# Moving dense products, softmax scores and a gate eviction in the mixer of a two-block transformer kernel

### What does this kernel compute?

```python
def hybrid_mixer(u, w_in, fox_f_bias, gdn_conv_w, gdn_a_log, gdn_dt_bias, gdn_out_norm):
    proj = u @ w_in
    fq, fk, fv, ff, gq, gk, gv, gz, gb, ga = jnp.split(proj, SPLIT_POINTS, axis=-1)
    fox = forgetting_attention(fq..., fk..., fv..., ff + fox_f_bias)
    qkv = causal_conv_silu(jnp.concatenate([gq, gk, gv], axis=-1), gdn_conv_w)
    ...
    o = gated_delta_rule_chunked(q, k, v, g, beta)
    o = rms_norm(o, gdn_out_norm) * jax.nn.silu(gz...)
    return jnp.concatenate([fox, o...], axis=-1)

def forgetting_attention(q, k, v, f_logit):       # per block of 128 queries
    s = jnp.einsum('bhqd,bshd->bhqs', q_blk, k)
    s = s + F_blk[..., None] - F[:, :, None, :]
    s = jnp.where(pos_blk[:, None] >= k_pos[None, :], s, -jnp.inf)
    p = jax.nn.softmax(s, axis=-1)
    return jnp.einsum('bhqs,bshd->bqhd', p, v)

def gated_delta_rule_chunked(q, k, v, g, beta):   # A = I + L, per chunk of 64 tokens
    u = lax.linalg.triangular_solve(A, v_beta, left_side=True, lower=True)
    w = lax.linalg.triangular_solve(A, k_beta * jnp.exp(g)[..., None], left_side=True, lower=True)
    ...
```

### What does the change do?

On TensorE the steps of the second value product (`tokens(values, 1, ...)`, eight in all) are dealt out anew: two follow `updates(1)` ahead of the first scores, one follows the first scores, and one stands behind `updates(2)`. `scores(1, 0)` and `scores(1, 1)` each move up by half a level. The transposes of the first exponentials (`soft_to_keys(0, ...)`) move from behind level 4 to behind `products(3)`, and the first gate rows and the last gate rows move back. VectorE takes the second scores half a level earlier. ScalarE evicts the first gate rows (a Silu) behind the exponentials of the second query tile instead of the first.

```diff
-            tokens(values, 1, 0, 3)
+            tokens(values, 1, 0, 2)
 ...
             wait(pool_set, OF_KEYS)
             products(1)
-            tokens(values, 1, 3, 5)
+            tokens(values, 1, 2, 4)
             updates(1)
+            tokens(values, 1, 4, 6)
             wait(gates_set, ROWS_F)
             wait(fox_set, 1)
             scores(0, 0)
+            tokens(values, 1, 6, 7)
 
             products(2)
             wait(qkT_set, OF_Q)
             key_products(qT)
-            tokens(values, 1, 5, DC)
             updates(2)
-            gate = wide[pe.slot()]
-            tokens(gate, 0, 0, 3)
+            tokens(values, 1, 7, DC)
+            scores(1, 0)
 
             products(3)
-            scores(1, 0)
-            updates(3)
-            scores(1, 1)
-            tokens(gate, 0, 3, 5)
-
-            products(4)
-            tokens(gate, 0, 5, 7)
-            updates(4)
-            tokens(gate, 0, 7, DC)
             soft_to_keys(0, 0)
             soft_to_keys(0, 4)
-            last_gate_rows(0, 1)
+            gate = wide[pe.slot()]
+            tokens(gate, 0, 0, 2)
+            updates(3)
+            tokens(gate, 0, 2, 3)
+            scores(1, 1)
+
+            products(4)
+            tokens(gate, 0, 3, 5)
+            updates(4)
+            tokens(gate, 0, 5, DC)
 
             products(5)
             wait(pool_set, OF_QD)
             heads_to_features(qd)
-            last_gate_rows(1, 2)
+            last_gate_rows(0, 1)
             updates(5)
             mem_to_features = MEM["pe_transposes"](pe, to_act)
-            last_gate_rows(2, 3)
+            last_gate_rows(1, 2)
             soft_to_keys(1, 0)
             soft_to_keys(1, 4)
 ...
             soft_to_keys(1, 12)
+            last_gate_rows(2, 3)
             fox_values(0)
 ... (VectorE)
             updates(2)
+            scored(1, 0)
 
             product_copies()
-            scored(1, 0)
+            largest(1, 0)
             updates(3)
-            largest(1, 0)
             scored(1, 1)
 ... (ScalarE)
             for t in range(T):
                 fox_exps(t)
-                if t == 0:
+                if t:
                     b = mine.take()
-                    evict(gz[:, t, :], ps[b][:], ACT.Silu)
+                    evict(gz[:, 0, :], ps[b][:], ACT.Silu)
                     a.eng.sem_inc(gz_set, 1)
```

### Where does the old version spend its time?

How to read it: one execution, slowest core, us unless ns; L and a number is a source line. 1 busy time by engine, 2 the same in 40 slices (tenths; PEclk the granted TensorE clock), 3 DMA queues, 4 the chain that set the end, 5 groups by cost and what they waited for, 6 DMA issues and landing times.

```text
span 1532.5 us, 28180 instructions
## 1 busy us (share of the span) xinstructions
PE 1488.5 (97%) x10916; PEld 1052.7 (69%) x10916; DVE 750.5 (49%) x1259; ACT 560.2 (37%) x917; POOL 133.4 (9%) x116
## 2 busy tenths in 40 slices
PE   8999999999999999999999999999999999999997
PEld 8999978767598799998897855664434344444442
DVE  5555447463573655554699967672221212221223
ACT  5333353024452543333647575132222222222221
POOL 3200010100000000000387400000000000000000
PEclk9999999999999999999999999999999999999999
DMA  9955384210654386544854532569999977987995
GB/s 327 313 168 187 142 280 177 85 57 1 217 182 146 132 304 205 201 137 165 297 203 166 195 108 98 185 262 373 377 410 408 369 276 287 383 319 290 400 363 212
DMA packets 153931, 360.40 MB, mean 235 GB/s; under 512 B 12159, under 2 KB 59471, under 8 KB 147280
## 3 DMA queue, kind: packets, MB, share of 16 engines
q1 hardware_dynamic: 150176, 352.48, 63.1%
q0 software_dynamic: 1792, 3.09, 0.8%
q10 hardware_dynamic: 1840, 3.17, 0.6%
HBM read 583.04 MB, written 2.16 MB: 382 GB/s over the span
## 4 chain that ended last, share of the span: by engine, by line
PE 85%; ACT 4%; DVE 4%; DMA 4%; issue 1%; SPq 1%; ACTq 0%; DVEq 0%
PE bank L703 15%; PE bank L3244 13%; PE bank L662 8%; PE bank L3272 7%; PE bank L2345 6%; PE bank L1115 5%; PE bank L3173 4%; PE bank L3153 4%; PE bank L1931 3%; PE bank L1948 3%; PE bank L2330 2%; PE bank L1429 2%; DMA ring<-in_w_exp_down 2%; PE bank L683 2%; PE bank L1126 2%; ACT arena L2877 1%
## 5 line engine op out<-in xcount | busy, mean ns | idle before, releaser
L776 DVE TENSOR_TENSOR w_low<-ring,w_high 128x2048 fp32r<-128x2048 f32 x60 | 137.3, 2292 | 78.3 <-ACT w_high L741 78.1
L741 ACT ACTIVATE w_high<-ring 128x2048 fp32r<-128x2048 f32 x60 | 114.5, 1912 | 62.9 <-PE bank L662 59.2
L3272 PE MATMUL bank<-ring,arena 128*32 128x512 f32 x768 | 119.4, 608 | 6.5 <-DMA ring<-in_w_exp_down 6.5
L3272 PE MATMUL bank<-arena 128*32 128x512 f32 x256 | 118.7, 608 | 0.0
L3244 PE MATMUL bank<-ring,xT 128*32 128x512 f32 x768 | 113.5, 592 | 2.8 <-DMA ring<-in_w_exp_gu 2.8
L3244 PE MATMUL bank<-ring,xn 128*32 128x512 f32 x768 | 112.8, 592 | 1.3 <-DVE xn L3465 1.3
L3244 PE MATMUL bank<-arena,xT 128*32 128x512 f32 x256 | 113.1, 592 | 0.0
L3244 PE MATMUL bank<-arena,xn 128*32 128x512 f32 x256 | 112.5, 592 | 0.0
L3471 DVE SCALAR_TENSOR_TENSOR arena<-bank,arena 128x256 f32<-128x256 f32 x32 | 15.5, 484 | 196.2 <-ACT arena L3543 196.2
L2570 DVE SCALAR_TENSOR_TENSOR bank<-arena,sm,bank 128x256 f32<-128x256 f32 x232 | 91.1, 482 | 0.0
L2263 POOL TENSOR_TENSOR ring_low<-ring,ring_tail 128x2048 fp32r<-128x2048 f32 x19 | 87.5, 4624 | 30.9 <-ACT ring_tail L610 30.9
(11 more groups left out here) (642 smaller groups left out, 3113.7 us busy)
## 6 DMA issues: line engine op xcount, KB each, us to landing
ring<-in_w_exp_gu SPq DMA_DIRECT2D x256, 512.0 KB
ring<-in_w_exp_down SPq DMA_DIRECT2D x97, 1024.0 KB, 9.2
ring<-in_w_exp_gu SPq DMA_DIRECT2D x66, 1024.0 KB, 6.0
arena<-in_w_exp_gu SPq DMA_DIRECT2D x128, 512.0 KB
arena<-in_w_exp_down SPq DMA_DIRECT2D x32, 1024.0 KB
ring<-in_w_in SPq DMA_DIRECT2D x42, 768.0 KB, 6.1
ring<-in_ffn_w_gate SPq DMA_DIRECT2D x21, 1024.0 KB, 6.5
ring<-in_ffn_w_up SPq DMA_DIRECT2D x21, 1024.0 KB, 9.3
```

What stands on the lines that cost most here:

```text
L741: ac.eng.activation(high[:], raw_piece(s, p), ACT.Copy).then_inc(high_set[p], 1)
L776: v.eng.tensor_tensor(low[:], raw_piece((base + a) % NS, p), high[:].bitcast(F32), ALU.subtract).then_inc(low_set[p], 1)
L3272: ins = mm(ps[6 + n][r, :], hidT[:, j, r], down_of(g, i)[:, j, n * 512:(n + 1) * 512], start=j == 0, stop=j == 1, skip_group_check=True)
```

### How long did it take before?

| | |
|---|---|
| median of 3 runs | 1531.55 us (1529.73 to 1532.14) |
| the profiled execution | 1534.26 us, span 1532.5 us |
| mean granted TensorE clock | 0.992 |
| PE (TensorE matmul) busy | 1488.5 us (97%) |
| DVE (VectorE) busy | 750.5 us (49%) |
| ACT (ScalarE) busy | 560.2 us (37%) |
| chain of waits that ended last | PE 85%, ACT 4%, DVE 4%, DMA 4% |

### Faster or slower?

Run time stayed within half a per cent, up by 0.35%.

| | before | after |
|---|---|---|
| median, 9 runs each | 1529.73 us (1525.45 to 1532.14) | 1534.29 us (1532.98 to 1537.37) |
| ratio after to before | | 1.0035, 95% interval 1.0024 to 1.0046 |
| the profiled execution, span | 1534.26 us, 1532.5 us | 1533.05 us, 1531.3 us |

The kernel became slower by 0.35%; the two medians differ by 4.56 us. The profiled execution of before was slower than all nine runs in the table, so the two spans can't be compared as they stand. What can be compared is the stretch that the change touches. From the start of the last step that both kernels share (the transposes of the first level, at 301.55 us before and at 300.72 us after) to the start of the first output product (384.35 us and 387.50 us), TensorE needed 82.80 us before and 86.78 us after: 3.98 us more.

A forecast was written before the change was run, and what follows sets the result against it. TensorE was taken to set the time, so its lost time counts: 5.2 us back, 6.9 us lost, so 1.7 us slower (about 0.1%, called no change), 1533.3 us; range 1529.5 to 1537.0 us.

The forecast's parts named there:

- A new wait of 5.2 us for the first exponentials: At the first softmax transposes, now right behind the third products: TensorE waits for ScalarE's exponentials, about 5.2 us lost.
- A new wait of 1.7 us at the second updates: Between first scores and second updates: about 3.1 us of TensorE work against VectorE's 4.8 us, about 1.7 us lost.
- The wait of 1.8 us for the second exponentials goes: At the second softmax transposes: the second exponentials come earlier, so TensorE's wait of 1.8 us goes.
- The low clock behind the first scores mostly goes: 3.4 us back: Behind the first scores, 6.75 us at 0.50 clock cost about 3.4 us; dense products around the scores should mostly end it.
- The strongest way to a slower end: New idle time of 5 us lets the clock fall as long as before: another 3.4 us, so 1536.7 us.

### Why was the prediction right in its range and too mild in its size?

The main cause of the slower time is the new place of the first softmax transposes on TensorE. They stand right behind the third products, and ScalarE's chain in front of them (value eviction, squares of the memory rows, table load, eight exponentials) isn't done by then. TensorE waits 5.45 us for it, and the 3.70 us of work behind that wait run at half the clock. With the transposes and the gate steps behind them about one level later and all else as changed, the kernel took 1530.45 us, level with the kernel before (ratio 1.0001, 0.9985 to 1.0018), beside 1534.40 us for the changed kernel on the same chip. Moving the transposes up in the kernel before, with the value products left as they were, made it 4.1 us slower by the medians; 2.0 us of that show as waits in its trace.

Point by point:

- *A new wait of 5.2 us for the first exponentials, because the values now end late and ScalarE needs 8.8 us from there.* Right: 5.45 and 5.46 us in two traces. The chain was shown from both ends: with the squares behind the exponentials on ScalarE, and nothing changed on TensorE, the wait was 2.69 us, and with the values ended ahead of the first scores it was gone and the kernel took 1530.01 us.
- *A new wait of 1.7 us at the second updates, because too little work is left between the first scores and them.* Right: 1.66 or 1.67 us in the five traces with this dealing of the value products in which the clock was full. In the first trace of the changed kernel it was only 0.16 us, because the three groups ahead of it ran at the lower clock and took 1.5 us more: that time would have been waited out anyway.
- *The wait of 1.8 us for the second exponentials goes.* Right, and 0.3 us of a wait at the last scores went with it.
- *The low clock behind the first scores mostly goes: 3.4 us back.* This is the step that failed. It took a fall of the clock in one trace as a fixed cost of the kernel before. A second trace of that kernel kept the clock at 1.00 there and lost about 1.7 us behind the last scores instead (four records of gate rows in 3.64 us, against 1.98 us at full clock). In the first trace of the changed kernel the clock fell behind the first scores all the same, to 0.51 for 3.40 us. And the value products dealt around the first scores, tried alone, gave back at most 0.5 us: ratio 1.001 (0.9997 to 1.0022). Without this term the prediction's own waits, 6.9 us lost and 1.8 us back, give 5.1 us.
- *The strongest way to a slower end: the clock falls again behind the new wait, 3.4 us.* It fell in both traces of the changed kernel, so it was no outer case here, and it cost about half of that: 1.76 us in the first (transposes 1.97 us against 1.09 us, two gate steps 2.86 us against 1.98 us) and 1.83 us in the second.

The sum mended: lost 5.45 + 1.76 + 1.67 = 8.9 us, back 1.77 + 0.32 = 2.1 us, so 6.8 us against a kernel before whose clock never falls in the stretch that the change touches (from the transposes of the first level to the first output product). The kernel before took 82.80 us for this stretch in its first trace and 81.60 us in its second, 1.66 us of these lost to the clock. At full clock it would need 81.60 - 1.66 = 79.9 us, and the changed one took 86.78 us: 6.8 us more. The real kernel before lost about 1.7 us to the clock in the second trace and about 2.9 us in the first (82.80 - 79.9), which leaves 5.2 or 4.0 us. Measured were 4.6 us by the medians of nine runs each. The prediction said 1.7 us and "no change". That the sum comes so near the median is in part chance, for the rest of the kernel took from 1441.7 to 1449.7 us in the ten traces.

There was luck in the time too. The forecast of 1533.3 us lies only 1.0 us below the measured 1534.29 us because it started from a median of three runs of the kernel before, 1531.55 us, where nine runs gave 1529.73 us. As a difference it was 1.7 us against 4.6 us.

The record shows the cause in one more way. Every execution has its granted clock on record, and the time goes with it: the 60 executions of the kernel before that stood beside the experiments run from 1523.17 us at 0.999 to 1534.62 us at 0.993. The last column below is an estimate that takes this out: a fit of one straight line of time over granted clock, with an offset for each kernel, to 134 executions (95% intervals, if the executions are independent). The middle column is what TensorE waits in the stretch, from one trace of each kernel.

| kernel | waits in the stretch beyond the 2.09 us of the kernel before, us | time beyond the kernel before at equal clock, us |
|---|---|---|
| changed (second trace) | 5.0 | 5.0 ± 0.7 |
| changed, squares later on ScalarE alone | 2.3 | 2.3 ± 1.2 |
| changed, transposes and gate eviction put back | 2.2 | 2.6 ± 1.1 |
| changed, transposes and gate steps one level later | 2.0 | 1.5 ± 0.9 |
| changed, values ended ahead of the first scores (1.4 us of slow work ahead of a wait counted as waiting) | 0.8 | -0.4 ± 1.0 |
| before, transposes moved up | 2.0 | 2.5 ± 1.1 |
| before, values dealt anew | 1.7 | 1.5 ± 0.9 |

In six of the seven the waits give the time within its interval, and moving the squares alone takes 2.8 us off both. As far as this estimate goes, the lost time is these waits, with the falls of the clock on top, and the wait for the first exponentials is the largest of them.

What stays open: putting the transposes back to their old place, with the gate eviction, took away the wait of 5.45 us, but the ratio on record stayed at 1.0034 (1.0022 to 1.0046), as high as the whole change's, and the median 3.2 us above the kernel before's. Its trace shows 2.6 us of waiting for the second exponentials, low clock behind it, and 1.7 us at level 2, which is 2.2 us more waiting than before; the rest of its distance is not shown. How often the clock falls in the stretch in the kernel before isn't known either: its two traces have one fall each, at different places.

### What carries over to other kernels?

When consumer work moves up in an engine's fixed order, follow its producer's whole queue back to the event that starts it; here the start was the end of the value products, which the same change had moved back, and the 8.8 us from there to the last exponential could be read off one timeline of ScalarE. Dense work dealt to one gap is taken from another: look at what the emptied gap was hiding (here the 1.7 us at the second updates). And don't book a fall of the clock in one trace as a gain: take a second trace of the same kernel first, or price the change with the fall and without it.

### What did the runs show of the hardware?

Where TensorE's granted clock falls from full speed (2.4 GHz) to half of it (1.2 GHz) differs between executions of one kernel. The same instructions of the kernel before ran at 0.50 behind the first scores in one trace and at 1.00 in the other; those of the changed kernel ran at 0.51 there in one trace and at full speed in the other. In both cases TensorE had been busy with small matmuls, with no idle time. Behind its idle times of 5.45, 2.69 and 2.62 us in these kernels the work ran at the lower clock for some microseconds; behind those of 1.77 and 1.67 us, with the values dealt anew alone, it didn't, but behind one of 1.53 us, with the transposes one level later, it did. The Trainium skill, on the page "TensorE: Matmul & The Clock Gate", Part 1, says that "the default state is throttled, and activity releases the throttle". The traces agree in so far as the work behind the 5.45 us wait came back from 0.50 to full speed after 3.70 us; the falls under a busy TensorE are not explained by that sentence. The page also says that the same kernel can show different counts of slow matmuls from run to run, which it tells of a kernel's start; here the traces show such a difference in the middle of one.

A low clock can be free: in the changed kernel it cost 1.5 us of work ahead of a wait that is 1.67 us at full clock and 0.16 us behind the slow work. The stretch from the transposes of the first level to the first output product took 86.78 us with that fall and 86.87 us without it.
